# Input parts of the sparse projection's first two blocks, made in the last feed-forward panel

## The chip, the cores and the metric

The kernel runs on one core of one Trainium2 chip. The metric is the device time of one execution in microseconds (us); the number shown for a version is the median of its runs. Profiled executions also give a span, from the first to the last instruction recorded.

## What is computed

One step of a two-layer decoder trunk, over 512 prompt tokens and 8 single sample tokens (520 columns), model width 1024 (8 chunks of 128 rows). The reference, cut to the part around the change:

```python
for i in range(DEPTH):                       # layer 0: gated linear attention, layer 1: sparse attention
    hp = rms_norm(xp, norm_mix[i])           # x * gain / sqrt(mean(x*x) + eps)
    if i % N_MIXERS == 0:
        op, sp = gla_mixer(hp, s0, *gw)
    else:
        op, rp = nsa_prompt(hp, nw)          # starts with z = h @ w_in
    xp = xp + op
    xp = xp + sq_relu_mlp(rms_norm(xp, norm_mlp[i]), mlp_up[i], mlp_down[i])

def nsa_project(h, pos, w_in, b_gate, g_q, g_k):
    z = h @ w_in                             # q, six groups of keys and values, gates
    q = partial_rope(rms_norm(q, g_q), pos)
```

The step in question is the seam between the feed-forward of layer 0 and `z = h @ w_in` of layer 1.

## The kernel before, in words

**Layout.** The activations lie transposed in SBUF: 128 rows of a chunk on the partitions, 520 tokens along the free axis, 8 chunks. `xT` is the residual stream. A float32 product is made of three faster ones: each operand is split in a high part (a copy rounded to fp32r, made by ScalarE) and a rest (the operand minus that copy, made by VectorE or GpSimd), and TensorE adds high*high, high*rest and rest*high. One block of output (128 rows by 520 tokens) from 8 input chunks is thus 8 x 3 x 2 = 48 matmuls of 128x260.

**Order.** Every engine's program is written out by hand, one Python block for each engine, and the engines meet at counting semaphores. An engine works strictly in its written order: what stands behind a waiting instruction waits too. `claim` waits for a PSUM slot (four of them) to be free, `await_product` for a product to be full.

**The last feed-forward panel** (`panel(PANELS - 1, 0, True)` on each engine, `panel(i, 0)` on TensorE) ends with eight down products, one for each chunk c of the residual stream. On VectorE, each is scaled (L2286), added to `xT` (L2289), followed by the rest of a weight block for c < 4 (L2150), then multiplied by the norm's gain into `x_times_gain` (L2304, `h_ready`), and its square is added to a running sum (L1856, `sum_ready`; the first is a copy). ScalarE makes the high part of the next weights (L1422, or L1368 for the first two projection blocks) and the square (L1174).

**The seam.** After the last panel ScalarE makes the high parts of the projection's input, `u_high`, from `x_times_gain`, chunks 0 to 7 in order (L1584). GpSimd makes the rests of chunks 0 to 3 (L1059) and VectorE those of 4 to 7 (L2321). They lie in `u_part`, which the down products of the same feed-forward read until their end, so none of it can be written earlier. Ahead of its four rests GpSimd makes the rest of the second block's weights (`projection_rest(1)`, L1048), behind a wait for the last chunk's sum of squares.

**The projection.** `steps()` lays down the order: block z0, z1, then the small product nm0 (mean square of z0's heads), z2, sw0 (rotation) and nm1, z3 and so on, 20 blocks. TensorE issues six dummy matmuls (L2707), and then z0 with a wait for each chunk's rest (`chunk_wait`); before chunk 6 it takes `mean_square(2)` (L2686), whose root (ScalarE, L1164) and reciprocal (VectorE, L1835) make `rstd`. VectorE multiplies z0 by `rstd` (L2358) out of PSUM, ScalarE squares it (L1608), and only then can nm0 (L2686) run; `root_of` and a second reciprocal follow from nm0. Before the multiplication of z0, VectorE also makes masks and row numbers (L2325 to L2329). `projection_high(n + 2)` on ScalarE and `projection_rest(n + 2)` on GpSimd prepare the weights of block n + 2 once block n is full.

Of the kernel before, what the change touches and what calls it, by code (L numbers as in the profile page):

```python
# [15 lines left out]
F32 = mybir.dt.float32  # L16
# [3 lines left out]
ALU = mybir.AluOpType  # L20
# [6 lines left out]
T = NP + NS  # L27
HT = T // 2
# [76 lines left out]
def trunk(nc, ins, outs):  # L105
    ctx = ExitStack()
    with ctx:
# [142 lines left out]
        x_times_gain = cols("nq", DC * T, DC * T).rearrange("p (c t) -> p c t", t=T)  # L250
        nk = carve("nk", 4 * T).rearrange("p (c t) -> p c t", t=T)
# [548 lines left out]

        def projection_parts(n):

            return pw_late if n % 2 and chunks[n][0] == "kv" and chunks[n][1] in KV_LAST else pw_part[n % 2]
# [143 lines left out]
        def _(pool):  # L947
# [107 lines left out]
            pool.wait_ge(sum_ready, 3 * DC)  # L1055
            projection_rest(1)
            for c in range(DC // 2):
                pool.wait_ge(mixed_high_ready, DC + c + 1)
                nc.gpsimd.tensor_tensor(u_part[1][:, c, :], x_times_gain[:, c, :], u_part[0][:, c, :].bitcast(F32),  # L1059
                                        ALU.subtract).then_inc(mixed_rest_ready[0], 1)  # L1060
            for what, n in steps():
                if what == "z" and n + 2 <= len(chunks):
                    projection_rest(n + 2)
                    if n == 6:
                        pool.wait_ge(mixed_rest_ready[0], DC)
                        pool.wait_ge(mixed_rest_ready[1], DC)
# [84 lines left out]
        def _(act):  # L1151
# [225 lines left out]
            def feed_forward(layer, x_before):  # L1377
# [167 lines left out]
                def panel(i, start, last):  # L1545
# [11 lines left out]
                    for n in range(DC):  # L1557
# [12 lines left out]
                        if last and layer == 0:  # L1570
                            square(x_before + DC + 3 * DC, 2, n)

# [9 lines left out]
            for c in range(DC):  # L1582
                act.wait_ge(h_ready, DC + c + 1)
                nc.scalar.activation(u_part[0][:, c, :], x_times_gain[:, c, :], ACT.Copy).then_inc(mixed_high_ready, 1)  # L1584
            root(rstd, ("ms", 2))
# [235 lines left out]
        def _(dve):  # L1821
# [334 lines left out]
            def feed_forward(layer, before):  # L2156
# [112 lines left out]
                def panel(i, start, last):  # L2269
# [13 lines left out]
                    for c in range(DC):  # L2283
                        ps, fr = await_product(dve, ("ff", layer), i, DC + c)
# [39 lines left out]
            dve.wait_ge(x_ready, X_FF0)  # L2324
            nc.vector.tensor_scalar(future_b, C("future"), -1.0, None, ALU.mult)  # L2325
            nc.vector.tensor_copy(hidden_b, C("hidden").rearrange("p (t n) -> p t n", t=TT)).then_inc(mask_ready, 1)

            dve.wait_ge(nsa_small_in, 48)
            nc.vector.tensor_scalar(rows_of, pages, float(PAGE // CS), C("row_in_page"), ALU.mult, ALU.add)\  # L2329
                .then_inc(rows_known, 1)  # L2330
# [22 lines left out]
            for what, n in steps():  # L2353
                kind, j = chunks[n]
                if what in ("z", "gt"):
# [5 lines left out]
                    dve.sem_inc(fr, 1)  # L2361
                elif what == "nm":
# [313 lines left out]
        def _(pe):  # L2676
# [316 lines left out]

            def chunk_wait(k):

                if k == 6:
                    mean_square(2)
                pe.wait_ge(mixed_rest_ready[k // 4], DC // 2 + k % 4 + 1)
# [429 lines left out]
```

## Time and profile before

| | us |
|---|---|
| runs, median of 3 (lowest to highest) | 1776.57 (1774.37 to 1780.36) |
| profiled execution | 1776.89 |
| its span | 1774.2 |
| TensorE busy in the span | 1641.7 (93%) |
| VectorE, ScalarE, GpSimd busy | 1119.7, 808.7, 442.2 |

The profiled execution lasted 2.7 us longer than its span. Its time is 0.3 us above the median. The mean granted TensorE clock was 0.969 of full speed.

### The profile page before, as it was taken

What the parts mean: (1) busy time and instruction counts of PE and PEld (TensorE: products, weight loads), DVE (VectorE), ACT (ScalarE), POOL (GpSimd) and SP (SyncE); (2) the same over time, 40 slices, a digit from 0 to 9 for tenths busy, and PEclk for the clock granted to TensorE, in tenths of its full rate; (3) what the DMA queues carried; (4) which work ended last, traced back from release to release, by engine and by line L of the source; (5) the groups of instructions that cost most, each with busy time, mean ns of one, the idle gap of its engine ahead of it and who ended that gap; (6) DMA issues with size and microseconds to landing.
All of it is one profiled execution on the core that took longest, in us unless ns stands there. A gap on an engine that the chain in (4) does not pass through costs nothing.

```text
span 1774.2 us, 33600 instructions
## 1 busy us (share of the span) xinstructions
PE 1641.7 (93%) x13687; PEld 1522.0 (86%) x13695; DVE 1119.7 (63%) x1667; ACT 808.7 (46%) x1349; POOL 442.2 (25%) x368
## 2 busy tenths in 40 slices
PE   7999769999999998999797897898988999999997
PEld 6989648999999997999787896676755999999997
DVE  6061567776676765686866865676423776767573
ACT  4253454444444443221455544687753452626261
POOL 4344344000000003443223222697912100000000
PEclk9999979999999999999999998899999999999999
DMA  4212142222313132321232110001294312223121
GB/s 182 78 66 96 52 149 99 96 103 88 124 66 141 49 142 101 122 73 60 108 108 96 51 58 1 1 2 65 85 370 194 127 64 96 102 90 116 73 95 48
DMA packets 26149, 170.15 MB, mean 96 GB/s; under 512 B 2155, under 2 KB 13979, under 8 KB 16235
## 3 DMA queue, kind: packets, MB, share of 16 engines
q1 hardware_dynamic: 23434, 133.31, 20.1%
q0 software_dynamic: 2592, 35.13, 5.2%
q8 instruction: 86, 1.41, 0.3%
q14 instruction: 37, 0.30, 0.1%
HBM read 156.26 MB, written 12.17 MB: 95 GB/s over the span
## 4 chain that ended last, share of the span: by engine, by line
PE 76%; DVE 10%; ACT 8%; issue 3%; POOL 1%; DMA 0%; ACTq 0%; DVEq 0%; SPq 0%; PEldq 0%
PE slot L2956 19%; PE slot L2717 18%; PE slot L2885 15%; PE slot L3077 3%; PE slot L2908 3%; PE slot L2686 2%; PE slot L3171 2%; PE slot L3085 2%; PE slot L3186 2%; PE slot L3159 1%; PE slot L3055 1%; ACT phase L1734 1%; DVE xt_rest L2440 1%; ACT phase L1748 1%; PE slot L2761 1%
## 5 line engine op out<-in xcount | busy, mean ns | idle before, releaser
L2885 PE MATMUL slot<-h_high,w_high 128*128 128x260 f32 x784 | 222.1, 283 | 1.7 <-DVE normed_x L2228 1.7
L2885 PE MATMUL slot<-h_high,w_rest 128*128 128x260 f32 x784 | 221.6, 283 | 0.0
L2885 PE MATMUL slot<-h_rest,w_high 128*128 128x260 f32 x784 | 221.4, 282 | 0.0
L2956 PE MATMUL slot<-u_high,w_high 128*128 128x260 f32 x1024 | 206.7, 283 | 0.0
L2956 PE MATMUL slot<-u_rest,w_high 128*128 128x260 f32 x1024 | 205.8, 282 | 0.0
L2956 PE MATMUL slot<-u_high,w_rest 128*128 128x260 f32 x1024 | 205.4, 282 | 0.0
L2956 PEld LDWEIGHTS slot<-u_high,w_rest 128*128 128x128 f32 x1024 | 157.9, 188 | 0.0
L2956 PEld LDWEIGHTS slot<-u_high,w_high 128*128 128x128 f32 x1024 | 157.4, 188 | 0.5
L2956 PEld LDWEIGHTS slot<-u_rest,w_high 128*128 128x128 f32 x1024 | 157.6, 188 | 0.0
L1048 POOL TENSOR_TENSOR pw_rest<-weights,pw_high 128x1024 fp32r<-128x1024 f32 x18 | 43.2, 2400 | 439.9 <-ACT pw_high L1368 423.5
L1106 POOL TENSOR_SCALAR phase<-phase 128x128 f32<-128x128 f32 (+3 forms) x128 | 140.5, 1114 | 44.9 <-DVE phase L1844 44.5
L2885 PEld LDWEIGHTS slot<-h_high,w_high 128*128 128x128 f32 x784 | 147.8, 189 | 3.3 <-DVE normed_x L2228 2.3
L2885 PEld LDWEIGHTS slot<-h_high,w_rest 128*128 128x128 f32 x784 | 147.6, 188 | 0.0
L2885 PEld LDWEIGHTS slot<-h_rest,w_high 128*128 128x128 f32 x784 | 147.6, 188 | 0.0
L1422 ACT ACTIVATE w_high<-weights 128x1024 fp32r<-128x1024 f32 x64 | 67.8, 1059 | 105.3 <-PE slot L2956 90.2
L2286 DVE TENSOR_TENSOR normed_x<-slot,base 128x520 f32<-128x520 f32 x64 | 44.7, 699 | 107.8 <-PE slot L2956 107.3
L3077 PE MATMUL slot<-xt_high,w_high 128*128 128x256 f32 x256 | 78.8, 308 | 13.3 <-DVE xt_rest L2440 9.0
L2150 DVE TENSOR_TENSOR w_rest<-weights,w_high 128x1024 fp32r<-128x1024 f32 x64 | 78.2, 1222 | 12.0 <-ACT w_high L1422 8.8
L2440 DVE TENSOR_TENSOR xt_rest<-phase,xt_high 128x768 fp32r<-128x768 f32 (+1 forms) x80 | 66.0, 826 | 17.3 <-ACT xt_high L1649 17.0
L1637 ACT ACTIVATE phase<-slot 128x256 f32<-128x256 f32 (+1 forms) x80 | 28.9, 361 | 104.7 <-PE slot L3055 85.3
L1734 ACT ACTIVATE phase<-slot,phase 128x128 f32<-128x128 f32 (+3 forms) x128 | 66.3, 523 | 17.1 <-ACT phase L1748 11.0
L3077 PE MATMUL slot<-xt_rest,w_high 128*128 128x256 f32 x256 | 72.9, 285 | 0.0
(465 smaller groups left out, 4502.1 us busy)
## 6 DMA issues: line engine op xcount, KB each, us to landing
weights<-in_wt SPq DMA_DIRECT2D x47, 2048.0 KB, 7.8
weights<-in_state SPq DMA_DIRECT2D x2, 2048.0 KB, 8.8
out<-weights SPq DMA_DIRECT2D x2, 2048.0 KB, 8.4
weights<-in_w SPq DMA_DIRECT2D x2, 2048.0 KB, 7.8
out<-phase SPq DMA_DIRECT2D x6, 512.0 KB
x_rows<-residual SPq DMA_DIRECT2D x1, 2080.0 KB, 6.8
residual<-x_rows SPq DMA_DIRECT2D x1, 2080.0 KB, 10.7
phase<-in_x_prompt SPq DMA_DIRECT2D x2, 1024.0 KB, 6.5
```

The lines of the kernel that those rows point to most:

```text
L1048: nc.gpsimd.tensor_tensor(rest[:, :, :], ring[:, t % 2, :, 128 * (n % 4):128 * (n % 4) + 128], high[:, :, :].bitcast(F32), ALU.subtract).t ...
L1106: last = nc.gpsimd.tensor_scalar(rows, rows, small[:, 8 * (n % 4) + 6 + a:8 * (n % 4) + 7 + a], None, ALU.mult)
L1422: nc.scalar.activation(homes[DOWN_HOME[n % 4]][0][:, :, :], ring[:, s, :, 128 * (n % 4):128 * (n % 4) + 128], ACT.Copy).then_inc(w_high_re ...
L1734: ins_ = nc.scalar.activation(pst[:, n % PST, a, 0:w], scores[:, a, :], ACT.Exp, scale=-1.0, bias=small[:, 8 * (n % 4) + a:8 * (n % 4) + a ...
L2150: nc.vector.tensor_tensor(rest[:, :, :], ring[:, s, :, 128 * (n % 4):128 * (n % 4) + 128], high[:, :, :].bitcast(F32), ALU.subtract).then_ ...
L2286: nc.vector.tensor_tensor(halves(gx), tok(ps), halves(rstd_sq), ALU.mult).then_inc(scale_ready, 1)
L2440: nc.vector.tensor_tensor(xt_rest[i % 3][:, 0:w], xt_raw[sp % 2][:, 0:w], xt_high[i % 3][:, 0:w].bitcast(F32), ALU.subtract).then_inc(xt_d ...
L2717: last = mm(ps[0:w.shape[2], a, 0:HT], w[:, k, :], m[:, k, HT * a:HT * a + HT], start=n == 0 and w is high and m is x_high, stop=n == DC - ...
L2885: last = mm(bank, weights[w][:, KH * half + k, :], h_part[m][:, of_h, k, :], start=start and k == 0 and w == 0 and m == 0, stop=k == KH - ...
L2908: last = mm(ps[:, a, 0:HT], w[:, c, :], m[a], start=c == 0 and w is high and m is x_high, stop=c == DC - 1 and w is rest)
L2956: last = mm(ps[:, a, 0:HT], w[:, k, :], m[:, k, HT * a:HT * a + HT], start=k == 0 and w is high and m is x_high, stop=k == DC - 1 and w is ...
L3077: last = mm(psh[:, c, 256 * half:256 * half + 256], w1_part[wp][:, 8 * half + sp, 128 * c:128 * c + 128], xt_part[xp][b][:, 256 + 256 * ha ...
```

## The change

For chunks 0 to 6 a second pair of high and rest, `early_high` and `early_rest`, is made inside the last panel: the high part by ScalarE right after the chunk's square, the rest by VectorE at the head of the next chunk's turn. They lie in `phase`, where the feed-forward's own input parts (`h_part`) lay; the last up product that reads those is over before the down products. z0 and z1 read these parts (chunk 7 from `u_part`), z0 without the dummy matmuls, with `mean_square(2)` ahead of chunk 7. `u_part` is still made as a whole, for z2 and later blocks, in another order (7 first), and z2 waits for its chunks. GpSimd makes three rests instead of four, and `projection_rest(1)` has lost its wait. The root of `rstd` comes before the last two copies on ScalarE, the reciprocal before the last rest on VectorE, and masks and row numbers come behind the multiplication of z0.

```diff
+        early_high = [part("early_high0", phase + 16 * T, 5, T), part("early_high1", phase + 2 * T, 2, T)]
+        early_rest = [part("early_rest0", phase + 21 * T, 5, T), part("early_rest1", phase + 4 * T, 2, T)]
...
+        U_HIGHS, U_RESTS = 2 * DC, DC // 2 + DC
+        U_HIGH_ORDER = (4, 0, 5, 1, 6, 2, 3)
+        high_of = {c: U_HIGHS + n + 1 for n, c in enumerate(U_HIGH_ORDER)}
+        rest_of = {c: U_RESTS + n + 1 for n, c in enumerate((4, 5, 6, 3))}
...
             projection_rest(0)
-            pool.wait_ge(sum_ready, 3 * DC)
             projection_rest(1)
-            for c in range(DC // 2):
-                pool.wait_ge(mixed_high_ready, DC + c + 1)
+            for c in range(3):
+                pool.wait_ge(mixed_high_ready, high_of[c])
                 nc.gpsimd.tensor_tensor(u_part[1][:, c, :], x_times_gain[:, c, :], u_part[0][:, c, :].bitcast(F32),
                                         ALU.subtract).then_inc(mixed_rest_ready[0], 1)
...
                         if last and layer == 0:
                             square(x_before + DC + 3 * DC, 2, n)
+                            if n < DC - 1:
+                                act.wait_ge(h_ready, DC + n + 1)
+                                nc.scalar.activation(early(early_high, n), x_times_gain[:, n, :], ACT.Copy)\
+                                    .then_inc(mixed_high_ready, 1)
...
-            for c in range(DC):
-                act.wait_ge(h_ready, DC + c + 1)
+            act.wait_ge(h_ready, 2 * DC)
+            for c in (DC - 1,) + U_HIGH_ORDER:
+                if c == 2:
+                    root(rstd, ("ms", 2))
                 nc.scalar.activation(u_part[0][:, c, :], x_times_gain[:, c, :], ACT.Copy).then_inc(mixed_high_ready, 1)
-            root(rstd, ("ms", 2))
...
                     for c in range(DC):
+                        if last and layer == 0 and c:
+                            dve.wait_ge(mixed_high_ready, DC + c)
+                            nc.vector.tensor_tensor(early(early_rest, c - 1), x_times_gain[:, c - 1, :],
+                                                    early(early_high, c - 1).bitcast(F32), ALU.subtract)\
+                                .then_inc(mixed_rest_ready[1], 1)
                         ps, fr = await_product(dve, ("ff", layer), i, DC + c)
...
-            for c in range(DC // 2, DC):
-                dve.wait_ge(mixed_high_ready, DC + c + 1)
+            for c in (DC - 1, 4, 5, 6, 3):
+                if c == 3:
+                    reciprocal_root(rstd)
+                dve.wait_ge(mixed_high_ready, high_of[c] if c < DC - 1 else U_HIGHS)
                 nc.vector.tensor_tensor(u_part[1][:, c, :], x_times_gain[:, c, :], u_part[0][:, c, :].bitcast(F32),
                                         ALU.subtract).then_inc(mixed_rest_ready[1], 1)
-            reciprocal_root(rstd)
...
+                    if (what, n) == ("z", 0):
+                        masks_and_rows()
...
+            def early_block(ps, n):
+
+                high, rest = projection_parts(n)
+                for k in range(DC):
+                    if n == 0:
+                        if k == DC - 1:
+                            mean_square(2)
+                        pe.wait_ge(mixed_rest_ready[1], DC // 2 + k + 1)
+                    x_high = early(early_high, k) if k < DC - 1 else u_part[0][:, k, :]
+                    x_rest = early(early_rest, k) if k < DC - 1 else u_part[1][:, k, :]
...
-                    if n == 0:
-                        zero_products(ps, 6)
-                    split_products(ps, projection_parts(n), u_part, wait=chunk_wait if n == 0 else None).then_inc(fu, 1)
+                    if n < 2:
+                        early_block(ps, n).then_inc(fu, 1)
+                    elif n == 2:
+                        split_products(ps, projection_parts(n), u_part, wait=chunk_wait,
+                                       order=(7, 0, 1, 2, 4, 5, 6, 3)).then_inc(fu, 1)
```

On VectorE, from chunk 7's square onward, the rows stood so before:

```order
L1856 TENSOR_TENSOR base<-base,normed_x 128x520
L2321 TENSOR_TENSOR u_rest<-phase,u_high 128x520 x4
L1835 RECIPROCAL base<-base 128x520
L2325 TENSOR_SCALAR phase<-base 128x128
L2326 CAST phase<-base 128x128
L2329 TENSOR_SCALAR phase<-phase,base 128x4
L2358 TENSOR_TENSOR phase<-slot,base 128x520 x2
```

and so of the change, from the early rest of chunk 6 onward (L2383 is the multiplication out of PSUM, L1871 the sum of squares):

```order
L2301 TENSOR_TENSOR early_rest_89<-phase,early_high_87 128x520
L2306 TENSOR_TENSOR normed_x<-slot,base 128x520
L2309 TENSOR_TENSOR residual<-residual,normed_x 128x520
L2324 TENSOR_SCALAR phase<-residual,base 128x520
L1871 TENSOR_TENSOR base<-base,normed_x 128x520
L2343 TENSOR_TENSOR u_rest<-phase,u_high 128x520 x4
L1850 RECIPROCAL base<-base 128x520
L2343 TENSOR_TENSOR u_rest<-phase,u_high 128x520
L2383 TENSOR_TENSOR phase<-slot,base 128x520
L2349 TENSOR_SCALAR phase<-base 128x128
```

Five rests now follow chunk 7's sum of squares instead of four, the fifth behind the reciprocal, and the masks stand behind the first multiplication.

On ScalarE, the same place before, from chunk 7's square (with the two before it) to z0's square (L1608):

```order
L1174 ACTIVATE normed_x<-residual 128x520 x3
L1584 ACTIVATE u_high<-phase 128x520 x8
L1164 ACTIVATE base<-slot,base 128x520
L1368 ACTIVATE pw_high_96<-weights 128x1024
L1608 ACTIVATE phase<-phase 128x520
```

and of the change, where L1584 is the early copy, L1600 the copy to `u_part` and L1174 the root:

```order
L1184 ACTIVATE normed_x<-residual 128x520
L1584 ACTIVATE early_high_87<-phase 128x520
L1184 ACTIVATE normed_x<-residual 128x520
L1600 ACTIVATE u_high<-phase 128x520 x6
L1174 ACTIVATE base<-slot,base 128x520
L1600 ACTIVATE u_high<-phase 128x520 x2
L1378 ACTIVATE pw_high_100<-weights 128x1024
L1623 ACTIVATE phase<-phase 128x520
```

The root has moved ahead of the last two copies. On TensorE nothing but the dummy matmuls is taken away, and the small product for `rstd` moves from before chunk 6 to before chunk 7.

## Rows read from the trace of the kernel before

**Rows 1.** The page's head: the span.

```profile
span 1774.2 us, 33600 instructions
```

**Rows 2.** Chain that ended last, 676 to 702 us: start, length, what.

```profile
676.00 1.08 PE slot L2956 x9
...
679.41 0.71 DVE base L1856
...
680.19 2.35 POOL pw_rest L1048
682.54 6.84 POOL u_rest L1059 x4
...
689.42 2.42 PE slot L2717 x18
691.84 0.88 PE slot L2686 x4
692.71 7.17 PE slot L2717 x60
```

**Rows 3.** Timeline of TensorE: start, us, what, [idle before, releaser].

```profile
684.29 0.80 PE L2717 MATMUL slot<-u_high,pw_high 128*128 128x260 f32 x2 [5.91 <-POOL u_rest L1059]
...
686.00 0.80 PE L2717 MATMUL slot<-u_high,pw_high 128*128 128x260 f32 x2
...
691.67 1.04 PE L2686 MATMUL slot<-base 128*128 128x260 f32 x4
...
699.72 1.04 PE L2686 MATMUL slot<-phase,base 128*128 128x260 f32 x4
...
838.53 0.63 PE L3027 MATMUL slot<-base,phase 128*128 128x128 f32 x4 [1.42 <-DVEq L2350]
```

**Rows 4.** Windows: length, busy of PE, PEld, DVE, ACT, POOL; PEclk, DMA, GB/s.

```profile
684.00:688.00 4.00, 3.63 (x13) 3.03 (x14) 4.00 (x3) 0.00 (x0) 4.00 (x4) 0.50 0.48 204
...
830.00:840.00 10.00, 8.59 (x73) 8.28 (x73) 2.97 (x6) 0.53 (x1) 1.02 (x1) 1.00 0.00 1
```

**Rows 5.** Timeline of VectorE in the last panel.

```profile
644.59 0.69 DVE L2286 TENSOR_TENSOR normed_x<-slot,base 128x520 f32<-128x520 f32 x1
...
659.91 0.70 DVE L2286 TENSOR_TENSOR normed_x<-slot,base 128x520 f32<-128x520 f32 x1 [1.79 <-PE slot L2956]
...
661.50 2.52 DVE L2304 TENSOR_SCALAR phase<-residual,base 128x520 f32<-128x520 f32 x1
...
677.11 0.70 DVE L2286 TENSOR_TENSOR normed_x<-slot,base 128x520 f32<-128x520 f32 x1 [2.72 <-PE slot L2956]
```

**Rows 6.** Timeline of GpSimd: start, us, what.

```profile
661.05 2.68 POOL L1048 TENSOR_TENSOR pw_rest<-weights,pw_high 128x1024 fp32r<-128x1024 f32 x1 [353.97 <-ACT pw_high L1368]
```

**Rows 7.** Rests of the seam on VectorE and GpSimd: ns, least, median, most.

```profile
L2321 DVE TENSOR_TENSOR u_rest<-phase,u_high x4: 1051/1780/1787, 682.0 to 686.4; 128x520 fp32r<-128x520 f32 x4
L1059 POOL TENSOR_TENSOR u_rest<-phase,u_high x4: 1738/1750/1752, 682.5 to 687.6; 128x520 fp32r<-128x520 f32 x4
```

**Rows 8.** Groups of the same size elsewhere: busy us, mean ns, idle before.

```profile
L2289 DVE TENSOR_TENSOR residual<-residual,normed_x 128x520 f32<-128x520 f32 x64 | 44.8, 700 | 9.4 <-DVE normed_x L2286 1.4
...
L1072 POOL TENSOR_TENSOR phase<-phase,base 128x520 f32<-128x520 f32 x14 | 18.3, 1310 | 0.6 <-POOL pw_rest L1048 0.5
```

**Rows 9.** Timeline of ScalarE at the seam.

```profile
679.28 4.30 ACT L1584 ACTIVATE u_high<-phase 128x520 fp32r<-128x520 f32 x8
...
698.72 0.64 ACT L1608 ACTIVATE phase<-phase 128x520 f32<-128x520 f32 x1 [3.48 <-DVE phase L2358]
```

**Rows 10.** Timeline of VectorE behind the seam.

```profile
693.48 3.40 DVE L1835 RECIPROCAL base<-base 128x520 f32<-128x520 f32 x1 [5.27 <-ACT base L1164]
696.92 0.90 DVE L2325 TENSOR_SCALAR phase<-base 128x128 bf16<-128x128 f32 x1
...
698.00 0.69 DVE L2358 TENSOR_TENSOR phase<-slot,base 128x520 f32<-128x520 f32 x1
```

**Rows 11.** Windows of a later stretch at the lower clock.

```profile
1100.00:1110.00 10.00, 6.09 (x27) 4.96 (x26) 6.62 (x21) 6.07 (x23) 4.78 (x8) 0.50 0.00 1
```

More of the change, by code:

```diff
@@ L799, in trunk, with early @@
         KV_OUT, CMP_OUT = 16 * 6, 16 * 6
+        U_HIGHS, U_RESTS = 2 * DC, DC // 2 + DC
+        U_HIGH_ORDER = (4, 0, 5, 1, 6, 2, 3)
+        high_of = {c: U_HIGHS + n + 1 for n, c in enumerate(U_HIGH_ORDER)}
+        rest_of = {c: U_RESTS + n + 1 for n, c in enumerate((4, 5, 6, 3))}
+        def early(parts, c):
+            return parts[c // 5][:, c % 5, :]
         def projection_parts(n):
@@ L1064, in _ @@
                     if n == 6:
-                        pool.wait_ge(mixed_rest_ready[0], DC)
-                        pool.wait_ge(mixed_rest_ready[1], DC)
+                        pool.wait_ge(mixed_rest_ready[0], DC // 2 + 3)
+                        pool.wait_ge(mixed_rest_ready[1], U_RESTS + 4)
                         pool.wait_ge(rows_known, 1)
@@ L2318, in _, with masks_and_rows @@
             feed_forward(0, X_GLA)
-            for c in range(DC // 2, DC):
-                dve.wait_ge(mixed_high_ready, DC + c + 1)
+            for c in (DC - 1, 4, 5, 6, 3):
+                if c == 3:
+                    reciprocal_root(rstd)
+                dve.wait_ge(mixed_high_ready, high_of[c] if c < DC - 1 else U_HIGHS)
                 nc.vector.tensor_tensor(u_part[1][:, c, :], x_times_gain[:, c, :], u_part[0][:, c, :].bitcast(F32),
                                         ALU.subtract).then_inc(mixed_rest_ready[1], 1)
-            reciprocal_root(rstd)
[L2324 to L2330, printed above, removed]
+            def masks_and_rows():
+                dve.wait_ge(x_ready, X_FF0)
+                nc.vector.tensor_scalar(future_b, C("future"), -1.0, None, ALU.mult)
+                nc.vector.tensor_copy(hidden_b, C("hidden").rearrange("p (t n) -> p t n", t=TT)).then_inc(mask_ready, 1)
+                dve.wait_ge(nsa_small_in, 48)
+                nc.vector.tensor_scalar(rows_of, pages, float(PAGE // CS), C("row_in_page"), ALU.mult, ALU.add)\
+                    .then_inc(rows_known, 1)
             def add_rotated(n):
@@ L2992, in _ @@
             feed_forward(0)
+            def early_block(ps, n):
[7 more added lines that the diff above has]
+                    x_rest = early(early_rest, k) if k < DC - 1 else u_part[1][:, k, :]
+                    for w, m in ((high, x_high), (high, x_rest), (rest, x_high)):
+                        for a in range(2):
+                            last = mm(ps[:, a, 0:HT], w[:, k, :], m[:, HT * a:HT * a + HT],
+                                      start=k == 0 and w is high and m is x_high, stop=k == DC - 1 and w is rest)
+                return last
             def chunk_wait(k):
-                if k == 6:
-                    mean_square(2)
-                pe.wait_ge(mixed_rest_ready[k // 4], DC // 2 + k % 4 + 1)
+                if k < 3:
+                    pe.wait_ge(mixed_rest_ready[0], DC // 2 + k + 1)
+                elif k < DC - 1:
+                    pe.wait_ge(mixed_rest_ready[1], rest_of[k])
             for what, n in steps():
@@ L3004, in _ @@
                     ps, fu = claim(pe, ("z", n))
-                    if n == 0:
-                        zero_products(ps, 6)
-                    split_products(ps, projection_parts(n), u_part, wait=chunk_wait if n == 0 else None).then_inc(fu, 1)
+                    if n < 2:
[3 more added lines that the diff above has]
+                                       order=(7, 0, 1, 2, 4, 5, 6, 3)).then_inc(fu, 1)
+                    else:
+                        split_products(ps, projection_parts(n), u_part).then_inc(fu, 1)
                 elif what == "nm":
```

## The prediction

> **What bounds the kernel now.** I read the page first: the span is 1774.2 us [rows 1] and TensorE is busy in 93% of it, so a stage is worth what TensorE idles or crawls in it. Then the chain of waits around the seam [rows 2]. The reader is to see it leave TensorE at 677.08 (the last down product), go through chunk 7 on VectorE to 680.12, through GpSimd's weight rest (2.35 us) and its four input rests (6.84 us), and come back to TensorE at 689.42. The timeline [rows 3] shows the price on TensorE: z0's first real matmul starts at 684.29, after 5.91 us idle, and a chunk then takes 1.71 us (684.29 to 686.00). The window from 684 to 688 has a granted clock of 0.50, the lower of its two levels, 1.2 instead of 2.4 GHz [rows 4], after that idle time. So the seam costs twice: waiting, and slow matmuls behind it.
>
> **What a seam without waiting takes.** At full clock 60 matmuls take 7.17 us [rows 2], 0.1195 us each, so a block of 48 takes 5.74 us. The product for `rstd` takes 0.88 us. From 677.08: z0 5.74, `rstd` 0.88, z1 5.74, end at 689.44. Before, z1 ended at 699.88 (692.71 + 7.17). TensorE would be 10.44 us ahead at the end of z1. That is the most the seam can give.
>
> **Does z0 find its input in time?** Chunks 0 to 6 of z0 need the early rests.
> - They cost VectorE seven subtractions of 0.70 us and ScalarE seven copies of 0.54 us (4.30/8, [rows 9]), all inside the panel. VectorE has no pause before product 1, but 1.79 us before product 4 and 2.72 us before product 7 [rows 5]. If each of the first three turns slips by a rest and a copy (1.24 us), VectorE lags 3.7 us at most, and pauses of about 2 us a turn take that back by product 5. What is queued behind it, the rests of the down weights 5 to 7, is needed two to three products (11 to 17 us) later, so I take this at nothing. Without that cover it would be 3.7 us.
> - GpSimd's second weight rest moves from 680.19 into the panel, behind ScalarE's high part in the turn of product 5, which is full one block after product 4 (659.91 + 5.74, [rows 5]). The first one shows what it does there: the TENSOR_SCALAR issued at 661.50 took 2.52 us, and ended 0.3 us after GpSimd's instruction (661.05 + 2.68) [rows 5, 6]. The same will happen to chunk 5's, some 2 us, with a pause like those before products 4 and 7 to absorb it. At nothing, too.
> - Chunk 7's chain is as before: sum of squares done at 680.12 [rows 2], ScalarE's copy at 679.28 + 0.54, VectorE's rest at 680.1 to 680.8. TensorE needs it at 677.08 + 7 x 0.717 + 0.88 = 682.98. In time by 2 us.
>
> So z0 and z1 run through, and the clock has no reason to fall.
>
> **Where the stall goes.** Next late is nm0, which waits for z0's square, which waits for the reciprocal of `rstd`. Before, none of this showed: nm0 started at 699.72, right behind z1 [rows 3]. Now TensorE is 10.44 us earlier, at 689.28, and the VectorE chain decides:
> - `rstd`'s product starts at 682.10. Before, the reciprocal came 1.81 us after it (691.67 to 693.48, [rows 3, 10]): possible from 683.9.
> - But VectorE's order has the rests of 7, 4, 5, 6 ahead of the reciprocal. Alone, such a subtraction takes 0.70 us [rows 8]; next to GpSimd's rests of the same kind it took 1.78 us [rows 7], and 1.05 us where only its start was shared. GpSimd's first rest waits for ScalarE's third copy, 679.28 + 3 x 0.54 = 680.9. So chunks 7 and 4 cost 0.70 each (to 681.5) and chunks 5 and 6 1.78 each: 685.1.
> - From the reciprocal's start to the end of z0's square it was 698.72 + 0.64 - 693.48 = 5.88 us [rows 9, 10]. The masks between (696.92 to 698.00, 1.08 us) go behind the multiplication, the rest of chunk 3 (0.70) comes in: 5.50 us. Square done at 690.6, nm0 at 690.65.
>
> nm0 is then 9.07 us earlier than before, after a stall of 1.4 us. z2 finds its rests: GpSimd's third waits for a copy behind the root (683.9 + 0.54), at about 684.5, and is done 1.75 us later at 686.3; the weights of z2 follow some 2.4 us later [rows 2], at 688.8, both before nm0 ends at 691.5. The moved masks stand ahead of z1's multiplication, which is ready at about that time; nm0's root and reciprocal follow nm0, so sw0 keeps its distance. The small transfers that the masks wait for are issued unchanged. Everything later waits on work, not on a fixed hour: it moves along.
>
> **The bounds.** If all five rests cost 1.78 us (three more at 1.08 extra each), nm0 comes 3.2 us later: gain 5.8. If 5 and 6 cost 0.70 too, the root decides at 683.9 and nm0 starts at 689.45: gain 10.3. I take 9.1, since 1.78 is the measured price of this very pair of instructions and only two of them can meet it.
>
> **A rule on the pair.** The rows show 1.78 us on VectorE and 1.75 us on GpSimd in lockstep, where alone the two cost 0.70 and 1.31 [rows 7, 8]; and a VectorE instruction that ended only with GpSimd's [rows 5, 6]. The Trainium skill (SBUF — State Buffer, "Who interferes with whom") says that VectorE with two SBUF inputs and a GpSimd instruction that reads SBUF exclude each other for the whole instruction. By that rule the rests alternate; chunk 6 would be done at 684.9 instead of 685.1, and the gain 9.3 instead of 9.1. The same rule speaks against this change, since it puts GpSimd's weight rest among VectorE's work of the panel; the sum above has that at nothing because of the pauses.
>
> **The sum.** 1776.89 (profiled execution) - 9.1 = 1767.8 us. That execution lies 0.3 us above the median of the runs, 1776.57, which changes nothing.
>
> **Rivals.**
> - *The new stall brings the low clock back.* TensorE waits 1.4 us for nm0, up to 4.6 at the worst bound. Against it: a wait of 1.42 us at 838.53 left its window at 1.00 [rows 3, 4]. For it: 5.91 us led to 0.50, and nothing between is shown here. Price as at the seam before: some three chunks at 1.71 - 0.72, 2 to 3 us. Time 1770.3.
> - *The pair costs more.* All five rests collide: gain 5.8, time 1771.1.
> - *A later stage takes some back.* Behind the projection there are stretches at the lower clock, such as the whole window from 1100 to 1110 [rows 11], and which of the short waits lead to them may shift with the program. Ten more such microseconds, with TensorE busy in 6.09 of them at half speed, cost about 3, twenty cost 6: time 1770.8 to 1773.8.
> - *Slower.* The same mechanism at the attention's start: if the low level there were extended by as much again, some 30 us more, matmuls at half speed would cost up to 15 us, and 1767.8 becomes 1783. It decides from 9.1 us of loss, that is, from some 20 to 30 us more at the lower level. Nothing in the change adds idle time there.
> - *It doesn't do what it says.* If an early rest were missing at 677, z0 would wait, and the idle time with its slow matmuls would return. It needs VectorE 2 us late at product 7, and a fallen clock; half of the gain then goes: 1772.3.
>
> **How the numbers follow.** Chances: the forecast 0.60, low clock at nm0 0.08, costlier pair 0.08, later stage takes some back 0.15, early parts late 0.05, slower 0.04. What a measurement of this kernel can tell from no change is about 0.3%, 5.3 us: faster means under 1771.2. The forecast, the low clock and most of the costlier pair (0.05) are faster, and half of the later-stage case (0.07): 0.80. The rest of these and the late early parts are within 0.3%: 0.16. Slower 0.04. The forecast's own range is 1765.5 to 1770: half a microsecond of root and hops either way, and 2 us of what later short waits do. The range asked for goes from 1764.5 up to 1772.5, into the later-stage case, leaving out the slower one and its edge.
>
> **What would show it.** In the profile after: no dummy matmuls and no idle time on TensorE at the end of the down products; granted clock 1.00 from there on; 48 early matmuls with the `rstd` product before the last 6; z1's end near 689.4; a wait before nm0 of 1 to 2 us, released by ScalarE's square, with VectorE's rests of 5 and 6 at about 1.8 us and its reciprocal from about 685; nm0 near 690.7; in the panel seven more rests on VectorE, with chunk 5's TENSOR_SCALAR stretched to 2 us; and the last stages all about 9 us earlier. I am wrong if TensorE waits inside z0, if nm0's wait is over 3 us, or if the distance shrinks by more than 2 us between nm0 and the end.

## The result: 0.6% faster, more than forecast and just outside the range

The changed kernel takes 1764.43 us, the median of six runs (1764.16 to 1764.87). The kernel before, in six runs around them, takes 1775.62 us (1772.05 to 1780.36). The ratio is 0.9936, with an interval from 0.9925 to 0.9947. That is a gain of 11.2 us where 9.1 were forecast, and a time 0.07 us under the low end of the range (1764.5).

Its profiled execution took 1764.16 us. From the page, the span against [rows 1]:

```profile
span 1761.9 us, 33602 instructions
```

The span is 12.3 us shorter. Four marks that stand in both traces split it: the start of VectorE's work on the last down product, nm0, the first transpose of the compression, and the first instruction that prepares the attention on GpSimd. Times in us from the span's start, and distances:

| mark or distance | before | after | difference |
|---|---|---|---|
| last down product is full | 677.11 | 675.00 | 2.11 |
| from there to nm0 (the seam) | 22.61 | 13.23 | 9.38 |
| nm0 to the compression | 146.53 | 146.55 | 0 |
| compression to the attention | 244.89 | 244.36 | 0.53 |
| attention to the end of the span | 683.1 | 682.8 | 0.3 |

So the seam gave 9.38 us, where the working had 9.07, and nothing of it was taken back later. Another 2.11 us were there before the seam began. Of these, 2.09 us were there already when VectorE took up the first down product of the last panel (639.17 against 641.26), so they arose in code that is the same in both kernels; the last experiments look at them.

The chain that ended last, after (start, length, what). It answers to [rows 2]:

```profile
674.98 1.66 issue
676.64 0.49 ACT normed_x L1184
677.13 0.05 issue
677.18 2.23 ACT u_high L1600 x4
679.41 0.02 issue
679.43 3.25 DVE u_rest L2343 x2
682.68 3.32 DVE base L1850
686.00 0.02 issue
686.02 0.87 DVE u_rest L2343
686.89 0.62 DVE phase L2383
687.52 0.02 issue
687.54 0.65 ACT phase L1623
688.18 0.04 issue
688.23 1.14 PE slot L2713 x4
```

GpSimd is gone from it. It leaves TensorE at 674.98 and comes back only at nm0, through ScalarE's copies, VectorE's rests of chunks 5 and 6, the reciprocal (L1850), the last rest, the multiplication of z0 and its square. TensorE did 96 projection matmuls and the `rstd` product beside all this and was idle only just before nm0. The timeline of TensorE, after (start, us, what, idle before it and the releaser), against [rows 3]:

```profile
679.86 1.04 PE L2713 MATMUL slot<-base 128*128 128x260 f32 x4
...
688.23 1.14 PE L2713 MATMUL slot<-phase,base 128*128 128x260 f32 x4 [0.87 <-ACT phase L1623]
```

One wait of 0.87 us is left where there were 5.91 us and the gaps between the chunks. The windows, after (length, busy of PE, PEld, DVE, ACT, POOL, granted clock, DMA, GB/s), against [rows 4]:

```profile
676.00:690.00 14.00, 13.13 (x103) 12.69 (x102) 12.20 (x14) 9.09 (x15) 7.77 (x5) 1.00 0.44 176
```

The granted clock is 1.00 and TensorE is busy in 13.13 of 14 us. The timeline of VectorE, after, against [rows 5, 7, 10]:

```profile
665.11 2.52 DVE L2324 TENSOR_SCALAR phase<-residual,base 128x520 f32<-128x520 f32 x1
...
668.33 0.70 DVE L2301 TENSOR_TENSOR early_rest<-phase,early_high 128x520 fp32r<-128x520 f32 x1
...
675.00 0.70 DVE L2306 TENSOR_TENSOR normed_x<-slot,base 128x520 f32<-128x520 f32 x1 [2.12 <-PE slot L2983]
...
677.92 1.31 DVE L2343 TENSOR_TENSOR u_rest<-phase,u_high 128x520 fp32r<-128x520 f32 x2
679.43 3.25 DVE L2343 TENSOR_TENSOR u_rest<-phase,u_high 128x520 fp32r<-128x520 f32 x2 [0.20 <-ACT u_high L1600]
682.60 3.39 DVE L1850 RECIPROCAL base<-base 128x520 f32<-128x520 f32 x1
686.02 0.87 DVE L2343 TENSOR_TENSOR u_rest<-phase,u_high 128x520 fp32r<-128x520 f32 x1
```

And that of GpSimd, after, against [rows 6, 7]:

```profile
664.66 2.68 POOL L1059 TENSOR_TENSOR pw_rest<-weights,pw_high 128x1024 fp32r<-128x1024 f32 x1 [3.04 <-ACT pw_high L1378]
...
678.95 3.17 POOL L1069 TENSOR_TENSOR u_rest<-phase,u_high 128x520 fp32r<-128x520 f32 x2 [11.61 <-ACT u_high L1600]
682.46 1.39 POOL L1069 TENSOR_TENSOR u_rest<-phase,u_high 128x520 fp32r<-128x520 f32 x1 [0.34 <-ACT u_high L1600]
```

Chunk 5's TENSOR_SCALAR took 2.52 us and ended (667.63) 0.29 us after GpSimd's weight rest (667.34), as forecast. VectorE's rests of 7 and 4 took 1.31 us together; those of 5 and 6, beside GpSimd's pair, took 3.25 us, 1.63 each.

### The profile page after: what moved, and what is told of

Its sections match the earlier page's. It is cut to its first block, busy times and chain, and to the rows that moved or that the text cites. A ratio compares the mean times of both kernels' runs of the same rounds, so it can differ in the third digit from the quotient of the medians.

```text
span 1761.9 us, 33602 instructions
## 1 busy us (share of the span) xinstructions
PE 1636.8 (93%) x13682; PEld 1518.6 (86%) x13689; DVE 1124.4 (64%) x1675; ACT 812.4 (46%) x1356; POOL 439.7 (25%) x367
## 4 chain that ended last, share of the span: by engine, by line
PE 76%; DVE 11%; ACT 9%; issue 3%; POOL 0%; DMA 0%; ACTq 0%; DVEq 0%; SPq 0%; PEldq 0%
PE slot L2983 20%; PE slot L2744 17%; PE slot L2912 15%; PE slot L3125 3%; PE slot L2935 3%; PE slot L2713 2%; PE slot L3133 2%; PE slot L3219 2%; PE slot L3234 1%; PE slot L3207 1%; ACT phase L1749 1%; PE slot L3103 1%; DVE xt_rest L2467 1%; ACT phase L1763 1%; PE slot L2788 1%
```

## Theories

Theory A: the seam works as the prediction says, and what the time shows beyond 9.4 us lies outside it, in stretches at the lower clock that fall differently in each execution. Rivals, each for one part: the new memory or code changed the stages ahead of the seam for good (B); the gain is one edit's, the removed wait on GpSimd or the new order, and the early parts add little (C); low clock, not waiting, was what the old seam cost (D); and GpSimd beside VectorE sets what is left of the stall (E).

## Experiments on the kernel before

Each ran beside the kernel before; every ratio below is to that kernel's runs of the same group. Their median was 1775.91 us for the first three kernels here and the first repeat of the changed one, 1776.21 for the order without the early parts, the wait put back, GpSimd behind and square first, and 1775.28 for the rest.

**The dummy matmuls.** 32 instead of 6 keep TensorE warm through the old wait.

```diff
-                        zero_products(ps, 6)
+                        zero_products(ps, 32)
```

> The kernel before with 32 dummy matmuls in place of 6 in the seam: they fill the 7.2 us until the first chunk's rest, so TensorE waits as long as before but without idle time. It measures the clock's share of the seam alone. Theory of the prediction (three chunks at 1.71 instead of 0.72 us): no window at the lower clock behind the seam, 2 to 3 us less, of which up to 0.6 is hidden in the wait for chunk 3: gain 1 to 2.5 us. Rival: the slow chunks are hidden behind GpSimd's rests, which come only every 1.75 us, and the gain is under 0.7 us.

Measured: 1775.49 us, ratio 0.9997 [0.9987, 1.0007]. The seam took 22.63 us, against 22.61. The window and the timeline of TensorE in this kernel, against [rows 3, 4]:

```profile
684.00:688.00 4.00, 2.23 (x14) 1.72 (x14) 4.00 (x3) 0.00 (x0) 4.00 (x4) 1.00 0.47 200
```

```profile
684.42 0.51 PE L2717 MATMUL slot<-u_high,pw_high 128*128 128x260 f32 x2 [0.32 <-POOL u_rest L1059]
...
686.12 0.51 PE L2717 MATMUL slot<-u_high,pw_high 128*128 128x260 f32 x2 [0.72 <-POOL u_rest L1059]
```

The clock is 1.00 instead of 0.50, and the chunks still start 1.70 us apart: each waits for one of GpSimd's rests of 1.75 us [rows 7]. TensorE at half speed had only filled that wait. "The seam costs twice" is wrong: the theory's gain of 1 to 2.5 us did not come, and D falls.

**GpSimd's wait alone.** The kernel before without the wait ahead of its second weight rest.

```diff
-            pool.wait_ge(sum_ready, 3 * DC)
```

> The kernel before, and of the change only the wait of GpSimd ahead of the second projection block's weight rest taken away. Theory of the prediction: the weight rest (2.35 us) moves into the panel and the four input rests of GpSimd start at about 680, not 682.5, so TensorE's first chunk comes 2.4 us earlier, the fourth too; gain 2.4 us, up to 3 with the clock back earlier; VectorE's TENSOR_SCALAR of chunk 5 is stretched to 2.5 us at no cost. Rival (the weight rest in the panel costs something there): the last down product comes later, or the gain is under 1 us.

Measured: 1773.05 us, ratio 0.9979 [0.9965, 0.9993], and a seam of 19.19 us: 3.42 less, a little more than the 2.4 to 3 expected. Its last down product came at 677.11, as before. The rests of GpSimd in this kernel:

```profile
679.98 5.97 POOL L1058 TENSOR_TENSOR u_rest<-phase,u_high 128x520 fp32r<-128x520 f32 x4 [10.53 <-ACT u_high L1583]
```

They start at 679.98 instead of 682.54 [rows 2] and, with VectorE's running beside only a part of them, take 5.97 instead of 6.84 us: 2.56 + 0.87 = 3.43. One third of the seam's gain is to be had by deleting one line.

**The kernel before, once more,** to see what the comparison resolves.

> The kernel before once more, unchanged. What it tells: how much of the 12.3 us between the two spans lies ahead of the seam and is no doing of the change. In the first pair of traces the last down product was full at 677.11 before and at 675.00 after, 2.1 us apart, and the seam itself (last down product full to nm0) shrank from 22.6 to 13.2 us. Theory A (stretches at the lower clock ahead of the seam differ between executions by themselves): its last down product comes anywhere from 674.5 to 678, its seam takes 22.6 us within 1 us, and its time differs from the runs of before by under 0.3%. Theory B (the changed program is faster ahead of the seam for a reason of its own, fixed in the program): its last down product comes at 677.1 within 0.3.

Measured: 1776.83 us, ratio 1.0005 [0.9993, 1.0016]. Its last down product was full at 676.98 and its seam took 22.61 us; both theories allow that. Its twelve runs lie between 1771.14 and 1779.77 us, so one program varies by more than 8 us here.

**The order without the early parts.** All edits at the seam but no early parts: `u_part` of chunk 7 first, GpSimd with three rests, z0 taking the chunks as they come, with the `rstd` product ahead of chunk 2.

```diff
-                    split_products(ps, projection_parts(n), u_part, wait=chunk_wait if n == 0 else None).then_inc(fu, 1)
+                        split_products(ps, projection_parts(n), u_part, wait=chunk_wait,
+                                       order=(7, 0, 1, 2, 4, 5, 6, 3)).then_inc(fu, 1)
```

> The changed kernel without the early parts: no early copies and rests in the panel, z0 and z1 read the common parts, z0 chunk by chunk in the new order 7, 0, 1, 2, 4, 5, 6, 3, with the six dummy matmuls and with the small product for rstd ahead of chunk 2 (the root stands before ScalarE's copy of chunk 2). All else of the change stays: GpSimd's weight rest in the panel, five rests on VectorE, root and reciprocal early. It splits the seam's 9.4 us (22.6 to 13.2 us from the last down product to nm0). Theory: the last rest (chunk 3, behind the reciprocal) is done 11.9 us after the last down product, as in the changed kernel, z0 ends 0.8 later and z1 5.7 behind: seam 18.3 to 18.8 us, so the order gives about 4 and the early parts about 5.2. Rival: the order alone gives nearly all, seam under 15 us. Second rival: the low clock comes back with the idle time and adds 1 to 3 us, seam 19.5 to 21.5.

Measured: 1773.53 us, ratio 0.9982 [0.9974, 0.9991], and a seam of 24.40 us, 1.79 longer than before. My expectation missed. TensorE's waits and VectorE's reciprocal in this kernel:

```profile
PE slot L2735 <- POOL u_rest L1069: 3.4, 2, 2.9
PE slot L2735 <- DVE u_rest L2334: 2.4, 1, 2.4
```

```profile
687.26 3.40 DVE L1846 RECIPROCAL base<-base 128x520 f32<-128x520 f32 x1 [3.66 <-ACT base L1174]
```

TensorE takes its work in order. The `rstd` product stood behind chunks that waited for late rests, so root and reciprocal came late (11.32 us after the last down product, against 7.60 in the changed kernel), and with them nm0. That the time is still shorter comes from outside the seam: this execution reached it 1.17 us earlier (675.94), and from the attention to its end it took 676.95 us instead of 683.1.

**The same with the `rstd` product early.**

```diff
-                if k == 2:
-                    mean_square(2)
...
+                    mean_square(2)
...
-                                       order=(7, 0, 1, 2, 4, 5, 6, 3)).then_inc(fu, 1)
+                                       order=(7, 0, 1, 4, 5, 6, 2, 3)).then_inc(fu, 1)
```

> The changed kernel without the early parts, mended: the small product for rstd stands behind the first chunk's wait, not ahead of chunk 2 (there it held the root back to 686.5 and the seam was 24.4 us, longer than before). z0 takes the chunks in the order 7, 0, 1, 4, 5, 6, 2, 3; the six dummy matmuls stay; no early copies and rests; all else as in the changed kernel. Theory: root, reciprocal and the rest of chunk 3 come as in the changed kernel, 11.9 us after the last down product; z0 ends 0.8 later, z1 5.7 behind it: seam 18.2 to 18.8 us; the order gives about 4 us of the 9.4 and the early parts 5.2. Rival: the low clock after the wait costs on top, seam 19.5 us or more.

Measured: 1768.94 us, ratio 0.9969 [0.9958, 0.998], and a seam of 18.29 us, as expected. Its waits on TensorE:

```profile
PE slot L2704 <- DVE u_rest L2334: 2.4, 1, 2.4
PE slot L2735 <- DVE u_rest L2334: 0.4, 1, 0.4
```

The wait of 0.4 us is the one for chunk 3's rest, the one behind the reciprocal:

```profile
681.88 0.70 DVE L2334 TENSOR_TENSOR u_rest<-phase,u_high 128x520 fp32r<-128x520 f32 x1
```

It is done 11.70 us after the last down product (670.88), and z0's last chunk and the whole of z1 stand behind it. With the early parts neither z0 nor z1 needs it. In this sequence of edits the seam's 9.38 us split into 4.32 for the order, the removed wait and the early `rstd` product, and 5.06 for the early parts. C holds for less than half. What the early parts would give with the old order, no run shows. After the wait of 2.4 us matmuls ran at the lower level here too (granted clock 0.64 from 676 to 680), but z0 had to wait for the last rest all the same.

## Experiments on the changed kernel

The changed kernel itself did not run in the group of the next three. Their times are set against the kernel before, and against the changed kernel they are judged by the distances in the traces.

**The wait put back.**

```diff
+            pool.wait_ge(sum_ready, 3 * DC)
```

> The changed kernel with GpSimd's wait for the last sum of squares put back ahead of the second weight rest. The weight rest (2.35 us) then runs at the seam, beside VectorE's rests. Theory (VectorE's subtraction and GpSimd's exclude each other): the rest of chunk 7 starts first and is untouched, so z0 runs through; the rest of chunk 4 ends only with the weight rest, the others alternate, the reciprocal starts about 2 us later, and so nm0: seam 15.3 us instead of 13.2, time 2 us over the changed kernel. Rival (the pair costs nothing that the root does not hide): seam within 0.5 us of 13.2.

Measured: 1769.68 us, ratio 0.9963 [0.9949, 0.9977]; seam 15.30 us, 2.07 more than 13.23. VectorE's and GpSimd's work in this kernel:

```profile
676.64 6.96 DVE L2344 TENSOR_TENSOR u_rest<-phase,u_high 128x520 fp32r<-128x520 f32 x4
683.53 3.39 DVE L1851 RECIPROCAL base<-base 128x520 f32<-128x520 f32 x1
```

```profile
676.80 2.77 POOL L1059 TENSOR_TENSOR pw_rest<-weights,pw_high 128x1024 fp32r<-128x1024 f32 x1 [16.48 <-DVE base L1872]
679.54 5.24 POOL L1070 TENSOR_TENSOR u_rest<-phase,u_high 128x520 fp32r<-128x520 f32 x3
```

GpSimd's 2.77 us sit among VectorE's rests, and the reciprocal comes 9.82 us after the last down product instead of 7.60. So GpSimd's moved step belongs to the gain even with the early parts in place. TensorE waits 2.93 us before nm0, and here the low clock does come back, as in the next kernel.

**GpSimd behind VectorE.** GpSimd's three rests start only after VectorE's rests of 7, 4, 5 and 6.

```diff
+            pool.wait_ge(mixed_rest_ready[1], U_RESTS + 3)
```

> The changed kernel with GpSimd's three rests held back until VectorE's rest of chunk 6 is done; nothing else. Theory (the two exclude each other): VectorE's rests of 4, 5, 6 take 0.62 to 0.70 us each instead of 3.25 for the last two, the reciprocal starts when the root is done, about 6.65 us after the last down product instead of 7.60; the wait before nm0 goes from 0.87 us to nearly nothing; z2 still finds GpSimd's rests and its weights in time or waits under 0.7 us: seam 12.3 to 12.6 us. Rival (VectorE is slow there for another reason, such as the 2 MB transfer running at that time): the rests still take 1.6 to 1.8 us each and the seam stays at 13.2.

Measured: 1768.66 us, ratio 0.9956 [0.9943, 0.9968]; seam 14.36 us, where 12.3 to 12.6 were expected. VectorE and GpSimd in this kernel:

```profile
679.74 0.70 DVE L2344 TENSOR_TENSOR u_rest<-phase,u_high 128x520 fp32r<-128x520 f32 x1 [0.20 <-ACT u_high L1601]
680.79 0.70 DVE L2344 TENSOR_TENSOR u_rest<-phase,u_high 128x520 fp32r<-128x520 f32 x1 [0.35 <-ACT u_high L1601]
681.97 3.40 DVE L1851 RECIPROCAL base<-base 128x520 f32<-128x520 f32 x1 [0.48 <-ACT base L1175]
685.41 2.92 DVE L2344 TENSOR_TENSOR u_rest<-phase,u_high 128x520 fp32r<-128x520 f32 x1
```

```profile
685.38 2.39 POOL L1059 TENSOR_TENSOR pw_rest<-weights,pw_high 128x1024 fp32r<-128x1024 f32 x1
```

Freed of GpSimd, the rests of 5 and 6 take 0.70 us each, and the reciprocal starts 6.66 us after the last down product, 0.94 earlier. E is right on the cause, and the transfer of 2 MB, the rival, is not it: from 676 to 690 the DMA moved 176 GB/s in this kernel as in the changed one. But the meeting only moved: GpSimd's next weight rest started 0.03 us before the rest of chunk 3 and held it for 2.92 us. The clock behind nm0, in a window of this kernel and in the same one of the kernel with the wait put back:

```profile
690.00:694.00 4.00, 4.00 (x19) 3.64 (x18) 2.04 (x2) 1.78 (x3) 2.37 (x1) 0.58 0.03 6
```

```profile
690.00:694.00 4.00, 4.00 (x25) 3.76 (x24) 2.13 (x1) 1.12 (x2) 2.34 (x1) 0.76 0.27 57
```

After waits of 2.0 and 2.93 us matmuls ran at the lower level, and nm0 to the compression took 148.12 and 147.91 us instead of 146.55. After the changed kernel's 0.87 us this window is at 1.00. So the rival of the low clock at nm0 is real and costs 1.4 to 1.6 us in these two kernels; the changed kernel does not wait that long.

**Square first.** VectorE takes the reciprocal and z0's multiplication ahead of the rests of 6 and 3, and the masks behind z1's.

```diff
+            seam_rests((DC - 1, 4, 5))
+            reciprocal_root(rstd)
...
+                        seam_rests((6, 3))
+                    elif (what, n) == ("z", 1):
```

> The changed kernel with VectorE's order changed: rests of 7, 4, 5, then the reciprocal, the multiplication of z0, the rests of 6 and 3, the multiplication of z1, and the masks last. Theory: the reciprocal starts with the root's end, 6.65 us after the last down product, z0's square is done 1.5 us before z1 ends, no wait before nm0: seam 12.35 us (z0 5.74, rstd 0.88, z1 5.74), 0.87 under the changed kernel; z2 finds chunks 6 and 3 in time; sw0 at most 0.3 us late: time 0.5 to 0.9 us under the changed kernel, at the edge of what can be measured. Rival: the wait turns up one step on, before z2 or sw0, and the time does not change.

Measured: 1768.26 us, ratio 0.9946 [0.9929, 0.9962]; seam 12.20 us and no wait before nm0. One wait came behind it. TensorE's wait, VectorE's mask and GpSimd in this kernel:

```profile
PE slot L2718 <- DVE phase L2398: 1.5, 1, 1.5
```

```profile
689.00 2.39 DVE L2352 TENSOR_SCALAR phase<-base 128x128 bf16<-128x128 f32 x1 [0.51 <-DVE phase L2386]
```

```profile
688.90 2.40 POOL L1059 TENSOR_TENSOR pw_rest<-weights,pw_high 128x1024 fp32r<-128x1024 f32 x1 [2.19 <-ACT pw_high L1378]
```

A mask that takes 0.23 us alone in the changed kernel was held until GpSimd was done, and sw0 waited for what stood behind it. The rival came true: nm0 came 1.03 us sooner, and a wait of 1.5 us before sw0 took that back (nm0 to the compression 148.15 us instead of 146.55).

**Masks further back still,** behind nm0's reciprocal, otherwise as the last.

```diff
-                    elif (what, n) == ("z", 1):
-                        masks_and_rows()
...
+                    if n == 0:
+                        masks_and_rows()
```

> The variant of VectorE's order once more (rests of 7, 4, 5, reciprocal, multiplication of z0, rests of 6 and 3, multiplication of z1), but with masks and row numbers behind the second reciprocal and its multiplication, where GpSimd rests. In the run before, the first mask instruction was held 2.4 us by GpSimd's weight rest, and TensorE waited 1.5 us before sw0. Theory: seam 12.2 us from the last down product to nm0, as there, and no wait before sw0, so that nm0 to the compression's first transpose takes 146.6 us as in the changed kernel, not 148.2: 1.0 us less than the changed kernel. Rival: another wait takes its place and seam plus projection stay at 159.8 us or more.

Measured: 1766.82 us, ratio 0.9957 [0.9943, 0.9971]. In the trace the whole of it is there: seam 12.20 us, nm0 to the compression 146.55, so 1.03 us less than the changed kernel. In the time it does not show; the changed kernel had 1764.84 in the same group. One microsecond is less than these intervals can tell, and I count neither version as better.

**Each early rest computed twice.** Seven more subtractions of 0.69 us in the panel.

```diff
+                            nc.vector.tensor_tensor(columns_of(phase + c % 2 * T, T), x_times_gain[:, c - 1, :],
+                                                    early(early_high, c - 1).bitcast(F32), ALU.subtract)
```

> The changed kernel with each of the seven early rests computed twice by VectorE in the panel (the second result goes to memory that nothing reads). It measures the cover of VectorE's added work. In the changed kernel VectorE's pause is 0.21 us before product 5, 0.23 before 6, 2.12 before 7. Theory (the panel covers it): with 0.70 us more in each turn VectorE starts products 5 and 6 late by about 0.5 and 1.0 us, and still waits 0.4 us for product 7; seam 13.2 us, time as in the changed kernel. Rival (the cover was used up already): the chunk 7 chain starts late and the seam grows by 0.7 us or more.

Measured: 1764.43 us, ratio 0.9942 [0.9922, 0.9962], seam 13.23 us as without them. VectorE before the last down product in this kernel:

```profile
674.56 0.69 DVE L2303 TENSOR_TENSOR early_rest<-phase,early_high 128x520 fp32r<-128x520 f32 x1
675.66 0.70 DVE L2308 TENSOR_TENSOR normed_x<-slot,base 128x520 f32<-128x520 f32 x1 [0.41 <-PE slot L2985]
```

The pause is 0.41 us, from 2.12. The panel had room for twice the early work; by my estimate from this row, a third time would have left no pause, since the seven extra subtractions took 1.71 us of it.

**The changed kernel again, twice.**

> The changed kernel once more, unchanged. Theory A (chance ahead of the seam): last down product anywhere from 674.5 to 678, seam 13.2 us within 0.5, ratio to before 0.9925 to 0.9955. Theory B (fixed in the program): last down product at 675.0 within 0.3 again.

> The changed kernel a third time, on the chip and in the rounds of the others. Seam 13.2 us and 146.55 us from nm0 to the compression, as in the first two traces. Theory A (what lies ahead of the seam differs by chance): the last down product comes anywhere from 673.5 to 677.2. Theory B (fixed in the program): 675.0 to 676.2.

Measured: 1765.70 us, ratio 0.9947 [0.9933, 0.9961], and 1764.84 us, ratio 0.9945 [0.9927, 0.9964]. The seam is 13.23 us in both. The last down product is full at 676.22 and at 671.74, against 675.00 in the first profile: the same code reached the seam in times 4.5 us apart. The third, 671.74, lies outside what either theory allowed (673.5 to 677.2, and 675.0 to 676.2). One place in that stretch, the window from 270 to 280, in the changed kernel's first and third profile:

```profile
270.00:280.00 10.00, 9.78 (x50) 5.95 (x50) 7.33 (x7) 4.91 (x6) 3.37 (x2) 0.84 0.26 108
```

```profile
270.00:280.00 10.00, 10.00 (x72) 8.15 (x71) 6.70 (x6) 4.27 (x6) 6.00 (x3) 1.00 0.10 41
```

The first has a stretch at the lower clock there and the third has none, for one program. The kernels with the wait put back and with the early `rstd` product lack it too, and they reached the seam at 673.71 and 670.88. The other eleven traces have it (0.83 or 0.84) and reached the seam between 675.00 and 677.25. That is A's mechanism, seen in one program. B is not excluded for all of it: four executions with the kernel before's code ahead of the seam came within 0.23 us of each other (676.98 to 677.21), the ten with the changed order came between 670.88 and 677.25. Whether a trace of the kernel before can also arrive at 672, none here shows; its times, though, varied by 6 to 10 us within each group.

## Why the prediction was right, and where it was wrong

- **Early parts in time.** Right: TensorE ran from the down products through z0 and z1 without idle time at a granted clock of 1.00. The doubled early rests measured the cover; the stretched TENSOR_SCALAR of chunk 5 came as told.
- **The stall at nm0.** Right place and right chain, released by ScalarE's square. Its size was 0.87 us of idle time, under the 1 to 2 us named as the sign. As a delay of nm0, which is what the 1.4 us counted, it was 1.03 us: 13.23 against the 12.20 of square first, where nm0 does not wait. The reciprocal was put 8.0 us behind the last down product and came 7.60 behind it: 0.2 us from the rests of 7 and 4, and 0.1 from those of 5 and 6, which took 3.25 + 0.20 us instead of 3.56. The steps from the reciprocal to the square were put at 5.50 and took 5.59.
- **The pair.** By the rule of the Trainium skill (SBUF — State Buffer, "Who interferes with whom") that such instructions shut each other out for their whole length, chunk 6 was to be done 7.8 us behind the last down product; it was at 7.68. The trace agrees, and so does the rest of chunk 3 in the kernel with GpSimd behind: it began 0.03 us after GpSimd's weight rest and ended 0.56 us after it. Two TENSOR_SCALARs, chunk 5's and the mask, were held in the same way (2.52 and 2.39 us). The gain by the rule, 9.3, was nearer to the 9.38 measured than the one I took.
- **The low clock at nm0.** A real rival, priced too high (2 to 3 us for 1.4 to 1.6), and rightly left aside: 0.87 us did not bring it, two longer waits did.
- **"The seam costs twice."** Wrong: slow matmuls filled time that GpSimd's rests took anyway. It did not enter the sum, because the sum compared the end of z1 in both kernels; as a term of its own it would have counted 2 to 3 us that were not there.
- **The sum and its range: the step that failed.** "1776.89 (profiled execution) - 9.1 = 1767.8". The term for the seam was 0.3 us small. The larger error is the other number: one profiled execution stood for the kernel before, and all that lies ahead of the seam and behind it was taken as fixed. Between the two profiled executions (1776.89 and 1764.16, 12.73 us apart) 9.38 us lie in the seam, 2.11 ahead of it, 0.81 behind it and 0.43 outside the spans. The three profiles of the changed kernel arrived 0.9 to 5.4 us sooner than the first of the kernel before. The range gave these parts too little: from 1767.8 down to 1764.5 there were 3.3 us, of which the seam's own bound (a gain of 10.3) took 1.2.
- **"Everything later waits on work, not on a fixed hour: it moves along."** So it was in this pair, within 0.8 us, but not in general. From the attention on, the code is the same in all fourteen traces. There 683.1 us remained in both profiles of the kernel before, and 682.7 to 682.9 in those of the changed kernel and in four of its variants. But 686.1 us remained with more dummy matmuls and without GpSimd's wait, 679.62 in square first, 678.46 with the early `rstd` product, and 676.95 with the order alone. The mean granted clock of the first 300 us of that stretch goes with it: 0.91 where 686.1 remained, 0.93 at 682.7 to 683.1, 0.94 at 679.62, and 0.95 in the two shortest. The longest and the shortest (more dummy matmuls, the order alone):

```profile
1091.30:1391.30 300.00, 258.58 (x2294) 196.62 (x2295) 166.50 (x405) 184.28 (x440) 173.10 (x162) 0.91 0.27 108
```

```profile
1092.65:1392.65 300.00, 258.64 (x2369) 199.62 (x2370) 170.67 (x410) 185.56 (x442) 175.45 (x162) 0.95 0.28 113
```

So the rival of a later stage that gives or takes a few microseconds is real, though in this pair it came to 0.3 us. Repeats of one program agreed in this stage, while small edits far ahead of it moved it by up to 6 us in one direction and 3 in the other. Why an edit puts more or fewer stretches at the lower clock there stays open.

How much of 11.2 us belongs to the change? The first interval allows 9.4 to 13.3 us, the second 6.9 to 11.9, the third 6.4 to 13.0. All three traces show the seam's 9.38 us. They lie within the second and the third interval and at the very edge of the first; with the 0.6 to 0.9 us that the traces show behind the seam they lie in all three. Whether these 0.6 to 0.9 us and the rest belong to the change is not settled: chance in the clock, which the repeated profiles show at this size, or a lasting effect outside the seam, which they do not exclude.

## What to carry to other kernels

Make the first inputs of a stage while the engine that makes them still waits in the stage before, and then follow the next value in line: here that one, the scale's root and reciprocal, decided what the early inputs were worth: the new order without early parts made the seam 1.79 us longer with the `rstd` product behind late chunks, and 4.32 us shorter with it early. Before a slow clock is counted as a cost, look whether each matmul waited for something that came no sooner at full clock, as the chunks here did: then it costs nothing. And give a forecast of a tenth of a percent a range that also covers how far executions of one program differ ahead of and behind the change.

## What the runs showed of the hardware

- One program, stretches at the lower clock in one execution and not in another: the window from 270 to 280 at 0.84 and 1.00, and the seam reached 4.5 us apart. Edits at the seam went with a mean clock of 0.91 to 0.95 in the 300 us behind the attention's start, 400 us later, and with 677 to 686 us for that code.
- In a dense stream of matmuls, waits of 0.87 and 1.42 us [rows 3, 4] left the granted clock at 1.00, and waits of 2.0, 2.4 and 2.93 us were followed by windows of 4 us at 0.58, 0.64 and 0.76.
- A weight rest of 2.4 us on GpSimd held VectorE instructions, small ones too, about until its end: 2.39 us for a mask of 128x128 that takes 0.23, 2.92 us for a rest that takes 0.70. In two of the three kernels that moved one engine's work out of the way, the meeting moved on to the next instruction.
